# Expert weights of a mixture-of-experts stage loaded as two half-size transfers, each half of a slot released by its own products

**Profile.** How to read it: one execution, slowest core, us unless ns; L and a number is a source line. 1 busy time by engine, 2 the same in 40 slices (tenths; PEclk the granted TensorE clock), 3 DMA queues, 4 the chain that set the end, 5 groups by cost and what they waited for, 6 DMA issues and landing times.

```text
span 2483.5 us, 34617 instructions
## 1 busy us (share of the span) xinstructions
PE 2449.0 (99%) x13775; PEld 1698.2 (68%) x13775; DVE 883.7 (36%) x1696; ACT 854.6 (34%) x1396; POOL 1009.8 (41%) x428
## 2 busy tenths in 40 slices
PE   8999999999999999999999999999999999999999
PEld 4544444444444443458889899888888898998887
DVE  0432122222122221153228755332332377554322
ACT  2211111101111111144457733544544477425443
POOL 0000000000000000028878545788788785546986
PEclk9999999999999999999999999999999999999999
DMA  9479999999999999945555333465555553324554
GB/s 354 184 310 429 429 429 430 430 430 429 430 430 429 429 430 430 386 165 198 190 167 182 113 109 111 156 211 189 172 193 190 177 171 122 120 88 159 195 185 145
DMA packets 95695, 653.65 MB, mean 263 GB/s; under 512 B 10641, under 2 KB 12993, under 8 KB 69473
## 3 DMA queue, kind: packets, MB, share of 16 engines
q1 hardware_dynamic: 95584, 652.11, 68.0%
HBM read 651.01 MB, written 1.06 MB: 263 GB/s over the span
## 4 chain that ended last, share of the span: by engine, by line
PE 86%; DMA 11%; DVE 1%; ACT 1%; POOL 0%; issue 0%; SPq 0%; DVEq 0%; ACTq 0%
PE bank L2080 19%; PE bank L748 13%; DMA ring<-in_expert_units 11%; PE bank L548 9%; PE bank L550 9%; PE bank L549 9%; PE bank L749 7%; PE bank L2067 4%; PE bank L1143 3%; PE bank L1748 2%; PE bank L2088 2%; PE bank L1796 1%; PE bank L2406 1%; PE bank L2096 1%; PE bank L1021 1%; PE bank L992 1%
## 5 line engine op out<-in xcount | busy, mean ns | idle before, releaser
L535 POOL TENSOR_TENSOR w_lo<-raw,w_hi 128x1024 fp32r<-128x1024 f32 (+2 forms) x424 | 1009.6, 2409 | 1461.3 <-ACT w_hi L529 1461.3
L2080 PE MATMUL bank<-ring,scratch 128*64 128x512 f32 x2304 | 514.1, 596 | 11.9 <-DMA ring<-in_expert_units 10.8
L748 PE MATMUL bank<-hT_both,w_hi 128*128 128x512 f32 x1408 | 496.1, 397 | 1.7 <-DVE hT_both L639 1.7
L529 ACT CAST w_hi<-raw 128x1024 fp32r<-128x1024 f32 (+2 forms) x424 | 422.4, 1042 | 173.5 <-PE bank L550 155.4
L749 PE MATMUL bank<-hT_both,w_lo 128*128 128x256 f32 x1408 | 394.4, 280 | 0.0
L2080 PEld LDWEIGHTS bank<-ring,scratch 128*64 128x64 f32 x2304 | 158.2, 137 | 329.5 <-issue 302.7
L748 PEld LDWEIGHTS bank<-hT_both,w_hi 128*128 128x128 f32 x1408 | 264.3, 188 | 67.2 <-issue 3.3
L749 PEld LDWEIGHTS bank<-hT_both,w_lo 128*128 128x128 f32 x1408 | 265.7, 189 | 0.6
L2316 DVE TENSOR_TENSOR scratch<-bank,scratch 128x512 f32<-128x512 f32 x64 | 44.3, 692 | 595.8 <-PE bank L2096 591.8
L826 DVE TENSOR_REDUCE scratch<-bank 128x256 f32<-128x512 f32 x88 | 60.9, 692 | 356.4 <-PE bank L749 356.3
L2080 PE MATMUL bank<-scratch 128*64 128x512 f32 x768 | 172.1, 596 | 2.8 <-DMA scratch<-in_expert_units 2.8
(11 more groups left out here) (365 smaller groups left out, 3257.6 us busy)
## 6 DMA issues: line engine op xcount, KB each, us to landing
ring<-in_expert_units SPq DMA_DIRECT2D x144, 2048.0 KB, 29.3
raw<-in_layer_halves SPq DMA_DIRECT2D x408, 512.0 KB, 4.3
scratch<-in_expert_units SPq DMA_DIRECT2D x48, 2048.0 KB, 30.2
ring<-in_first_units SPq DMA_DIRECT2D x5, 2048.0 KB, 24.1
scratch<-in_ple_units SPq DMA_DIRECT2D x2, 2048.0 KB, 11.0
raw<-in_layer_halves SPq DMA_DIRECT2D x8, 424.0 KB, 3.2
scratch<-in_norm_gains SPq DMA_DIRECT2D x6, 512.0 KB, 6.4
ring<-in_first_units SPq DMA_DIRECT2D x2, 1024.0 KB, 8.8
```

Source lines behind the costliest of these rows:

```text
L529: k.nc.scalar.copy(k.w[0][i % SPLIT_SLOTS][:, at], k.raw[n % RAW_SLOTS][:, 0:at.stop - at.start]).then_inc(k.shared("weights_hi"), 1)
L535: k.nc.gpsimd.tensor_tensor(k.w[1][i % SPLIT_SLOTS][:, at], k.raw[n % RAW_SLOTS][:, 0:at.stop - at.start], k.w[0][i % SPLIT_SLOTS][:, at], ...
L748: nc.tensor.matmul(bank[:, :], w[0], both, start=start, stop=False)
L2080: last = nc.tensor.matmul(b[g * SL:(g + 1) * SL, :], lhsT[:, c, :], w[:, c, g, :], start=start and c == 0, stop=stop and c == 3)
```

**Old kernel.**

| | value |
|---|---|
| median of 3 runs | 2486.65 us (2486.39 to 2490.8) |
| profiled execution | 2485.23 us, span 2483.5 us |
| TensorE (PE) busy | 2449.0 us, 99% of the span |
| products with the expert units, L2080 | 514.1 + 172.1 us busy, 2304 + 768 matmuls |
| chain that ended last | PE 86%, DMA 11%, DVE 1%, ACT 1% |
| DMA ring<-in_expert_units in that chain | 11% |
| expert units loaded | 144 + 48 transfers of 2048.0 KB, 29.3 and 30.2 us from issue to landing |

**Computes.**

```python
def moe(h, w_router, b_router, w_gate_up, b_gate_up, w_down, b_down):
    logits = (hf @ w_router + b_router).astype(jnp.float32)
    topv, topi = lax.top_k(logits, TOP_K)              # 4 of 32
    gates = jax.nn.softmax(topv, axis=-1)
    ...
    def expert_block(args):                            # rows of one expert
        xb, e = args
        gu = xb @ w_gate_up[e] + b_gate_up[e]
        g, u = gu[:, :D_EXPERT], gu[:, D_EXPERT:]
        g = jnp.minimum(g, SWIGLU_LIMIT)
        u = jnp.clip(u, -SWIGLU_LIMIT, SWIGLU_LIMIT)
        glu = g * jax.nn.sigmoid(SWIGLU_ALPHA * g)
        return ((u + 1.0) * glu) @ w_down[e] + b_down[e]
    ...
    out = jnp.zeros((T, D), h.dtype).at[row_token].add(ys * row_gate[:, None])
```

**Modification.** A unit is loaded by two transfers, one for its first 2048 columns and one for its last 2048, each with a semaphore of its own. TensorE waits for the first half before the first four matrix pieces of a product and for the second half before the other four. It signals `half_read` after each half (the second half of an odd unit is still told by the full PSUM bank), and SyncE refills each half of a slot when that half has been read. The first eight units are loaded in halves too.

```diff
+        self.second_arrived = [sem(f"second_half_arrived{i}") for i in range(SLOTS + EXTRA_SLOTS)]
...
-        self.pool = [sem(f"stage{i}") for i in range(124)]
+        self.pool = [sem(f"stage{i}") for i in range(116)]
...
                 for slot in range(SLOTS, SLOTS + EXTRA_SLOTS):
-                    sp.dma_start(k.ring[slot], dram["expert_units"][slot]).then_inc(k.arrived[slot], 16)
+                    expert_sync(k, sp, slot, dram["expert_units"][slot])
             b, n = uses.at[("rows", u, 1) if u < 4 else ("wout", 1, u - 4)]
             sp.wait_ge(k.bank_full[b], n + 1)
-            sp.dma_start(k.ring[u][:, :], dram["expert_units"][u]).then_inc(k.arrived[u], 16)
+            expert_sync(k, sp, u, dram["expert_units"][u])
...
+HALVES_TOLD = 3 * EXPERT_UNITS // 2
...
+def expert_sync(k, sp, slot, unit):
+
+    for half, arrived in enumerate((k.arrived[slot], k.second_arrived[slot])):
+        at = half * HALF
+        sp.dma_start(k.ring[slot][:, at:at + HALF], unit[:, at:at + HALF]).then_inc(arrived, 16)
...
             ahead = SLOTS + EXTRA_SLOTS + m
             it, u = group * GROUP + m // EXPERT_UNITS, m % EXPERT_UNITS
-            if u % 2 == 0:
-                sp.wait_ge(k.sem("first_unit_read"), it * (EXPERT_UNITS // 2) + u // 2 + 1)
-            else:
-                turn_filled(sp, (("rows", 0), ("rows", 1), ("y",))[u // 2], it)
-            sp.sem_inc(k.sem("unit_released"), 1)
             nxt = ((group * GROUP + ahead // EXPERT_UNITS) & (E - 1)) * EXPERT_UNITS + ahead % EXPERT_UNITS
             slot = ahead % (SLOTS + EXTRA_SLOTS)
-            to = k.ring[slot] if slot >= SLOTS else k.ring[slot][:, :]
-            sp.dma_start(to, dram["expert_units"][bass.ds(nxt, 1)].rearrange("o p n -> (o p) n")).then_inc(k.arrived[slot], 16)
+            unit = dram["expert_units"][bass.ds(nxt, 1)].rearrange("o p n -> (o p) n")
+            for half, arrived in enumerate((k.arrived[slot], k.second_arrived[slot])):
+                at = half * HALF
+                if u % 2 and half:
+                    turn_filled(sp, (("rows", 0), ("rows", 1), ("y",))[u // 2], it)
+                else:
+                    sp.wait_ge(k.sem("half_read"), it * HALVES_TOLD + u // 2 * 3 + u % 2 * 2 + half + 1)
+                sp.sem_inc(k.sem("half_released"), 1)
+                sp.dma_start(k.ring[slot][:, at:at + HALF], unit[:, at:at + HALF]).then_inc(arrived, 16)
...
             slot, before = at % (SLOTS + EXTRA_SLOTS), at // (SLOTS + EXTRA_SLOTS)
-            pe.wait_ge(k.arrived[slot], group * (16 * GROUP_UNITS // (SLOTS + EXTRA_SLOTS)) + 16 * (before + (2 if slot < SLOTS else 1)))
             unit = k.ring[slot] if slot >= SLOTS else k.ring[slot][:, :]
             w = unit.rearrange("p (c g n) -> p c g n", c=4, g=2)
-            for c in range(4):
-                for g in range(2):
-                    last = nc.tensor.matmul(b[g * SL:(g + 1) * SL, :], lhsT[:, c, :], w[:, c, g, :],
-                                            start=start and c == 0, stop=stop and c == 3)
+            for half, arrived in enumerate((k.arrived[slot], k.second_arrived[slot])):
+                first = 16 if half == 0 and slot < SLOTS else 0
+                pe.wait_ge(arrived, group * (16 * GROUP_UNITS // (SLOTS + EXTRA_SLOTS)) + 16 * (before + 1) + first)
+                for c in (2 * half, 2 * half + 1):
+                    for g in range(2):
+                        last = nc.tensor.matmul(b[g * SL:(g + 1) * SL, :], lhsT[:, c, :], w[:, c, g, :],
+                                                start=start and c == 0, stop=stop and c == 3)
+                if u % 2 == 0 or half == 0:
+                    last.then_inc(k.sem("half_read"), 1)
             return last
...
-                product(0, group, turn, b, xsel[:, 0:4, :], True, False).then_inc(k.sem("first_unit_read"), 1)
+                product(0, group, turn, b, xsel[:, 0:4, :], True, False)
```

More of the change, by code:

```diff
@@ L2112, in _ @@
                 b, full = turn_claim(pe, ("rows", 1), it)
-                product(2, group, turn, b, xsel[:, 0:4, :], True, False).then_inc(k.sem("first_unit_read"), 1)
+                product(2, group, turn, b, xsel[:, 0:4, :], True, False)
                 transposed(0, it)
@@ L2129, in _ @@
                 pe.wait_ge(*k.at("act_ready", it * 2 + 1))
-                product(4, group, turn, b, acts[:, 0:4, :], True, False).then_inc(k.sem("first_unit_read"), 1)
+                product(4, group, turn, b, acts[:, 0:4, :], True, False)
                 pe.wait_ge(*k.at("act_ready", it * 2 + 2))
```

**Effect.** The kernel needs nearly the same time, 0.36% more.

The changed kernel takes 2495.7 us (median of 9 runs, 2493.66 to 2504.68) against 2488.84 us for the kernel before, timed beside it (9 runs, 2484.86 to 2491.91). The ratio is 1.0036 with a 95% interval of 1.0024 to 1.0048: slower by 6 to 12 us. The direction is the one that was forecast, the size less than half of it.

The account below looks back on a forecast made before the run. The prediction took the load of expert weights to bound the stage where the change acts. Shorter rows at +25 us and halves at -3.6 us summed to about +22 us, giving 2508 us, range 2482 to 2521.

Parts of the forecast that it names:

- The direction: Whole kernel: slower, at a chance of 0.65, against 0.20 for the same and 0.15 for faster.
- the stage is bound by the load: Expert stage: loading weights sets the pace, six units taking 29.27 us at 430 GB/s against TensorE's own 28.03 us.
- releasing and waiting by halves gives a fixed amount: Both ends of the expert weight stream: a one-time gain of about 3.6 us together, nothing per turn.
- the 3.6 us forecast: Expert stage: 1.8 us from an earlier stream start, plus the last second half landing 1.8 us into its product.
- the stream begin half a product earlier: Start of the expert stream: begins 1.8 us earlier, moving all later arrivals by as much.
- the queue is never empty: DMA queue near the stage's end: never empty, so the release of a slot isn't what limits a turn.
- the extra waits and increments on TensorE hide: TensorE's products: no added time, as 32 matmuls of two units already run as one unbroken 7.09 us.
- The price of the rows: Expert weight stream: 8 KB rows make a unit take 5.02 us instead of 4.88, about 25 us over 180 units.
- The allowance made for short stretches: Rate of 8 KB rows: raised from about 414 to 418 GB/s because edges of short stretches depress measured rates.
- The strongest rival: Expert stream: 8 KB rows keep 430 GB/s, 3.6 us gained, 2483 us, counted as no change (chance of the same 0.20).

**Why the prediction was right in direction and wrong in size.**

The cause of the slowdown is the shorter rows. Cutting a unit by columns leaves each partition 8 KB in one piece instead of 16 KB, and the expert weights stream at 424 GB/s instead of 430. Over the 180 units from the start of the stream to the one that TensorE last waits for, the shorter rows cost 10.7 us: this took 884.47 us before, 895.20 with 8 KB rows but one whole transfer per unit (425 GB/s, time 1.0044 of the kernel before, 1.0027 to 1.0061), 895.21 with the two half transfers of the change but whole waits and releases, and 885.46 with two transfers per unit but 16 KB rows (430 GB/s, 1.0002, 0.9992 to 1.0011). With the change it took 896.17.

**That the stage is bound by the load** was right. The prediction compared six units at 430 GB/s (29.27 us) with the turn near the end (29.26 us) while TensorE alone needs 28.03. With the change the turn is 29.62 us; six units at 424 GB/s take 29.68 us. For the first 430 us of the stage TensorE never waited for a unit, since it began with eight in store; the slower stream is paid at the end all the same.

**That releasing and waiting by halves gives a fixed amount, and not something per turn,** was right; of the 3.6 us forecast the traces show 2.5. At the end 1.72 us less work follows the last landing, as forecast (1.8). At the start the prediction let the stream begin half a product earlier and every later arrival move by as much. The stream did begin 1.72 us earlier after the first product than with 8 KB rows released whole, but the 180th unit landed only 0.75 us earlier (898.55 us after the first product against 899.30). The prediction had checked at the end of the stage that the queue is never empty; in the first turn it does run short (197 GB/s from 164 to 166 us before the change), and there the lead shrank from about 1.4 to about 0.95 us. These are single traces. The times don't resolve it: the changed kernel with waits and releases put back to whole units took 1.0038 of the kernel before (1.0026 to 1.0049), the change itself 1.0036 (1.0024 to 1.0048).

**That the extra waits and increments on TensorE hide** was right: two products in a row take 7.09 us before and after.

**The price of the rows was the term mis-sized: +25 us forecast, 10.7 measured.** That a shorter row costs, and that the cost goes by the number of rows, was right. The prediction drew a line between 16 KB rows at 430 GB/s in a steady stretch and 4 KB rows at 385 GB/s in a stretch of 4 us, backed by 411 GB/s in 4.5 us at the start of the kernel where 8 KB halves land, and took 418 GB/s. (Its 414 for 8 KB is a line in the number of rows; a line in their length would give 400.) With 4 KB rows in the steady stream the rate was 414 GB/s, and with 8 KB rows 424. The same line drawn from 430 to 414 gives about 425 for 8 KB rows, so what failed is the 385 at its end: a rate read in a burst of a few microseconds stood for the price of the rows. What else lowers the rate in such a burst, no run shows. A row of the trace before could have warned of it: at the start of the kernel, the 5 us in which, by the order of issue, mostly a unit with 16 KB rows lands show 417 GB/s, as low as the neighbours with short rows.

```profile
10.50:15.50 5.00, 5.00 (x6) 1.96 (x7) 0.17 (x1) 0.20 (x1) 0.00 (x0) 1.00 1.05 417
```

The allowance made for short stretches, from 414 to 418, was too small: the loss against 430 was 6 GB/s and the forecast had 12. With the measured terms the prediction's own sum gives 10.7 - 2.5 = +8.2 us; the stage grew by 8.4 in the trace, and 0.36% of 2488.84 is 9.0.

**The strongest rival, that 8 KB rows stream at 430 and 3.6 us are won,** was wrong too, and about as far off as the forecast: the truth lay midway between 2483 and 2508 us.

What the change makes visible but what costs nothing is that SyncE's issue blocks, for 1.83 us in the median instead of 0.33. With at most eight half transfers in flight it took 0.33 us again, and the rate stayed at 424 GB/s and the time, in one run, at 2495.8 us.

**What to carry to other kernels.**

Where a steady stream of loads sets the pace, cut a transfer so that the piece in each partition stays long; a finer hand-over pays once at each end of the stream (here 0.75 us at its start and 1.7 at its end), while a shorter row is paid at every row (here 7.5 ns per row of an engine, 10.7 us in all). A second transfer by itself was cheap in this stream, when its rows stayed whole and it went over even or odd partitions; no run here shows halves that keep whole rows and on which a product can begin. And take a rate from a steady stretch of the same kind: a few microseconds of a burst showed 385 GB/s for 4 KB rows, and a steady stream of them ran at 414.

**What the runs showed of the hardware.**

A transfer that writes only partitions 0 to 63 or 64 to 127 ran at half the rate: 212 GB/s with the DMA engines shown busy all the time, and the kernel took 1.36 times as long, though both halves were always queued one behind the other. Split by even and odd partitions, again 64 to a transfer, the same bytes in as many transfers of the same row length ran at 430 GB/s. The Trainium skill, on the page "SBUF — State Buffer", in the section "Door 1: The DMA port swizzle", says that the rate depends on how many of the 16 ports the partitions reach, and its table gives the lower 64 partitions the eight even ports and the upper 64 the eight odd ones. By that rule the first split halves the rate and the second doesn't, and the two runs agree.

A second transfer per unit cost next to no time in the stream: 430 GB/s with one transfer of 2 MB or two of 1 MB, and 885.46 against 884.47 us for 180 units. The Trainium skill, page "DMA: Bandwidth & Descriptors", section "Anatomy of one DMA — SWDGE (gpsimd) path", puts a fixed cost of about 2 us on a DMA issued from GpSimd. Here the transfers were issued from SyncE and the queue was kept full, and no such cost shows in the rate.

A shorter row cost about 7.5 ns per row of a DMA engine: 10.7 us over 180 units for 8 KB rows, 32.0 us for 4 KB rows, against 16 KB rows.

SyncE's issue of a load took 0.33 us in the median with whole units of 16 KB rows, 1.83 us with two halves of 8 KB rows and 4.19 us with a whole unit of 8 KB rows; with at most eight halves in flight it took 0.33 us. The rate went by the rows and not by this: 430, 424, 425 and 424 GB/s.

Two pieces of an access pattern that touch on both ends were moved as one packet: the packet count did not change (95,694 against 95,695) until the halves were put in swapped places (120,270).
